# Softmax attention by token tile with unnormalised weights, conv inputs first in the projection, and the whole depthwise convolution on VectorE

## The chip, the cores and the metric

The kernel runs on one NeuronCore of a Trainium2 chip. The metric is the device time of one execution in microseconds (us). Engines: PE is TensorE (matrix products; PEld are its weight loads), DVE is VectorE, ACT is ScalarE, POOL is GpSimd, SP issues most of the DMAs. Each engine runs its own instruction list in order, and the engines wait for one another with semaphores. TensorE is granted one of two clocks, 1.2 or 2.4 GHz; the profile shows it as PEclk 0.50 or 1.00, and a mean of both where a stretch holds both.

## What is computed

Two trunk layers over 640 tokens (128 context tokens, then 512 latent tokens), model width 1024. The change lies in the second (odd) layer's mixer: a projection `z = h @ w_in` to 1792 columns, then a Conformer convolution beside a grouped-query attention, then an output projection of both. Cut to what matters:

```python
u_c, q, k, v = odd_project(h, ...)      # q, k RMS-normalised over 64, rotary on the latent tokens
# conv: val, gate = split(u_c); g = val * sigmoid(gate)
#       depthwise conv of 31 taps over time, + bias, layer norm over 512 channels, silu
# attention: 8 query heads, 2 key/value heads, head dim 64
s = einsum('bqhgd,bkhd->bhgqk', qblk, k) * 64 ** -0.5
p = softmax(s, axis=-1)
o = einsum('bhgqk,bkhd->bqhgd', p, v)
# context queries see the 128 context keys, latent queries 640 keys (128 cached + 512 own)
y = concat([conv_out, o]) @ w_out
```

The layer before it is a recurrent and pooling mixer with a dense SwiGLU, the sub-layer after it routes the tokens to 8 experts; neither is changed.

## The kernel before, in words

Activations lie transposed, channels on partitions and 640 tokens along the free axis. Weights stream from HBM through a ring of four `raw` slots, 256 output columns (a chunk) at a time; SP issues the loads in program order (`load`, and `ring_of`, `MANY` and `landed` keep the count of the loads per slot). ACT copies a chunk to `hi` (rounded, line 700), DVE subtracts to `lo` (line 1727), and PE forms each product in three passes (lines 1116 to 1118).

**Odd projection.** Seven chunks `c` run in the order 0 to 6: two of q, one of k and v, two of the conv values (`vp`), two of the conv gates (`gp`). For each, PE multiplies (`gemm_pair`), DVE takes both halves out of PSUM (`raw_out`, lines 1854 and 1860) and ACT adds the bias in place, with a sigmoid for the gates (line 769). Behind the last chunk DVE multiplies gate and value (line 2092, loop at lines 2088 to 2094), ACT squares q and k (line 907), PE sums them per head (line 1381), DVE and ACT form the root and DVE the reciprocal (line 2118), and five blocks are normalised and rotated in a chain of PE (lines 1398, 1406) and DVE (`qn`, `rope`, lines 2125 to 2139).

**Convolution.** 31 taps for each of four channel tiles, each tap one pass over 655 columns. Three tiles run on DVE in the order of the list `todo` (`taps(n)` issues the next n, line 2105); each tap is waited for before the next is issued (`link`). DVE does 8 of these 93 taps before attention and two in each step of it. The fourth tile runs on POOL, two instructions a tap (lines 2525, 2527), and ends with `c_pool`.

**Attention.** 40 steps `s`, head after head, each with five token tiles (`h, t = s // TT, s % TT`). A step's parts are spread over several passes of each engine's own loop, and that order is written out by hand:
- PE scores q against the keys into PSUM banks 0 to 3 (line 1455 for the context tile, line 1458 for the others, contraction over 64),
- DVE takes the row maximum (line 2164 or 2166) and scales it by -1/8 (line 2167),
- ACT takes exp into `pp` with the sum beside it (line 946),
- DVE takes the reciprocal of the sum (line 2172) and normalises `pp` (line 2173),
- PE transposes the 128-column blocks of `pp` (`turn`, line 1425 or 1428),
- ACT copies four of the blocks to `pt` and DVE the fifth (lines 922, 2180),
- when a head's five steps are done, PE weighs the values: `weigh`, v stationary with 64 columns, `pt` streaming 512 columns (lines 1440, 1441), one of five parts in each of the following steps, into PSUM banks 6 and 7.
The head's result is split to hi by ACT (`head_hi`, lines 928, 929) and to lo by DVE (`head_lo`, lines 2155, 2156). The next head's first `weigh` waits for both (`a_ohi`, `a_olo`).

After attention PE sums the convolution over channels (line 1471, it waits for `c_dve` and `c_pool`), the layer norm follows, and the output projection.

Of the kernel before, what the change touches and what calls it, by code (L numbers as in the profile page):

```python
# [77 lines left out]
MANY = [(ring_of(OIN + c), 3) for c in range(2)] + [(ring_of(OOUT + c), 1) for c in range(4)]  # L78
# [29 lines left out]
def hybrid_trunk_step(nc, a):  # L108

    ctx = ExitStack()  # L110
    with ctx:
# [117 lines left out]
        am = place("am", [P, 4, 2], at=off)  # L229
        off += 32  # L230
# [3 lines left out]
        pt = [place("pt0", [P, 5, TS], at=at_hh), place("pt1", [P, 5, TS], at=at_hl)]  # L234
        ptp = place("ptp", [P, 2, P], at=at_spare)
# [124 lines left out]
        c_pool = sem("c_pool")  # L360
        pchain = sem("pchain")
# [4 lines left out]
        a_norm = sem("a_norm")  # L366
        a_t = sem("a_t")
        a_kept = sem("a_kept")
        a_kept5 = sem("a_kept5")
        a_pv = sem("a_pv")  # L370
# [147 lines left out]
        def _(sp):  # L518
# [85 lines left out]
            for c in range(2):  # L604
                load(OIN + c, q_columns(c))
# [8 lines left out]
            load(OIN + 2, columns(w, 2 * D_A + 512))  # L614
            for c in range(3, 7):
                load(OIN + c, columns(w, (c - 3) * 256))
# [43 lines left out]
        def _(act):  # L660
# [238 lines left out]
            for c in range(7):  # L899
                split_hi(OIN + c + 2)  # L900
                in_place(6 + c, c, z_odd)
# [11 lines left out]
            def kept(s):  # L913

                h, t = s // TT, s % TT
                act.wait_ge(a_t, s + 1)
                if h >= 2:
                    act.wait_ge(a_pv, h - 1)
                if t == 0:
                    act.activation(ptp[:, h % 2, :], ps[:, 4, 0:P], ACT.Copy).then_inc(a_kept, 1)  # L920
                else:
                    act.activation(pt[h % 2][:, 0:4, (t - 1) * P:t * P], ps[:, 4, 0:512].rearrange("p (k c) -> p k c", k=4),
                                   ACT.Copy).then_inc(a_kept, 1)

            def head_hi(h):
                act.wait_ge(a_pv, h + 1)
                r = slice(HD * (h // 4), HD * (h // 4) + HD)
                act.activation(hh[r, 4 + h % 4, 0:TP], ps[r, 7, 0:TP], ACT.Copy)
                act.activation(hh[r, 4 + h % 4, TP:T], ps[r, 6, 0:TS], ACT.Copy).then_inc(a_ohi, 1)

            for s in range(NH * TT + 8):
                if s >= 12 and (s - 2) % TT == 0:
                    head_hi((s - 12) // TT)
# [5 lines left out]
                if s < NH * TT:  # L939
# [3 lines left out]
                    width = P if s % TT == 0 else T  # L943
                    src = ps[:, 2 * (s % 2), 0:P] if s % TT == 0 else ps[:, 2 * (s % 2):2 * (s % 2) + 2, 0:TH]
                    dst = pp[:, s % 2, 0:width] if s % TT == 0 else pp[:, s % 2, :].rearrange("p (a b) -> p a b", a=2)
                    act.activation(dst, src, ACT.Exp, scale=HD ** -0.5, bias=am[:, 1, s % 2:s % 2 + 1],
                                   accum_out=am[:, 2, s % 2:s % 2 + 1]).then_inc(a_exp, 1)
                if 2 <= s < NH * TT + 2:
                    kept(s - 2)

# [163 lines left out]
        def _(pe):  # L1114
# [302 lines left out]
            def turn(s):  # L1417

                pe.wait_ge(a_norm, s + 1)
                if s:  # L1420
                    pe.wait_ge(a_kept, s)
                if s > 1:
                    pe.wait_ge(a_kept5, s - 1 - (s - 1) // TT)
                if s % TT == 0:
                    pe.transpose(ps[:, 4, 0:P], pp[:, s % 2, 0:P], ident).then_inc(a_t, 1)
                    return
                for k in range(5):
# [3 lines left out]
            def weigh(h, k):  # L1431

                r = slice(HD * (h // 4), HD * (h // 4) + HD)
                if k == 0:
                    pe.wait_ge(a_kept, TT * (h + 1))
                    pe.wait_ge(a_kept5, (TT - 1) * (h + 1))
                    if h:
                        pe.wait_ge(a_ohi, h)
                        pe.wait_ge(a_olo, h)
                    pe.matmul(ps[r, 7, 0:TP], vt[:, 0, r], ptp[:, h % 2, :], start=True, stop=True)  # L1440
                last = pe.matmul(ps[r, 6, 0:TS], vt[:, 1 + k, r], pt[h % 2][:, k, :], start=k == 0, stop=k == 4, skip_group_check=True)  # L1441
                if k == 4:
                    last.then_inc(a_pv, 1)
# [3 lines left out]
            for s in range(NH * TT + 7):  # L1447
                if s < NH * TT:
                    h, t = s // TT, s % TT
# [12 lines left out]
                if s >= 7:  # L1462
                    weigh((s - 7) // TT, (s - 7) % TT)

            pe.wait_ge(c_dve, 3)
            pe.wait_ge(c_pool, 1)
# [14 lines left out]
            pe.wait_ge(a_olo, NH)  # L1481
# [231 lines left out]
        def _(dve):  # L1713
# [21 lines left out]
            dve.wait_ge(par_kept, 1)  # L1735
            lam = par[:, 1, LAM:LAM + 8]
# [108 lines left out]
            def raw_out(n, g, c, which):  # L1845
# [3 lines left out]
                bank = 4 * (c % 2)  # L1849
# [232 lines left out]
            dve.wait_ge(gp_pads, 1)  # L2082
            for c in range(7):
                raw_out(6 + c, OIN + c, c, z_odd)
                split_lo(OIN + c + 2)

            for c in range(NC):
                if c % 2 == 0:
                    dve.wait_ge(in_kept, 2 * (6 + 5 + c // 2 + 1))
                for lo_t, hi_t, cond in SEGS:  # L2090
                    p0 = (GC_P, GC_S)[cond]
                    last = dve.tensor_tensor(gp[:, c, p0:p0 + hi_t - lo_t], gp[:, c, p0:p0 + hi_t - lo_t], vp[:, c, lo_t:hi_t], ALU.mult)
                last.then_inc(gp_set, 1)

            conv_w = GC_W - 30
            todo = [(c, j) for c in range(NC - 1) for j in range(C_CONV)]

            def taps(n):
                for c, j in todo[:n]:
                    w = par[:, 2, NC * j + c:NC * j + c + 1]  # L2100
                    if j == 0:
                        dve.wait_ge(gp_set, NC)
# [8 lines left out]
                del todo[:n]  # L2111

# [39 lines left out]
            def head_lo(h):  # L2152
                dve.wait_ge(a_ohi, h + 1)
                r = slice(HD * (h // 4), HD * (h // 4) + HD)
                dve.tensor_tensor(hl[r, 4 + h % 4, 0:TP], ps[r, 7, 0:TP], hh[r, 4 + h % 4, 0:TP].bitcast(F32), ALU.subtract)
                dve.tensor_tensor(hl[r, 4 + h % 4, TP:T], ps[r, 6, 0:TS], hh[r, 4 + h % 4, TP:T].bitcast(F32), ALU.subtract).then_inc(a_olo, 1)

            for s in range(NH * TT + 8):
                if s < NH * TT:
                    dve.wait_ge(a_s, s + 1)  # L2160
                    if s >= 2:
                        dve.wait_ge(a_exp, s - 1)
                    if s % TT == 0:
                        link(dve.reduce_max(am[:, 0, s % 2:s % 2 + 1], ps[:, 2 * (s % 2), 0:P], AX_X))
                    else:
                        link(dve.reduce_max(am[:, 0, s % 2:s % 2 + 1], ps[:, 2 * (s % 2):2 * (s % 2) + 2, 0:TH], AX_XY))  # L2166
                    dve.tensor_scalar(am[:, 1, s % 2:s % 2 + 1], am[:, 0, s % 2:s % 2 + 1], -HD ** -0.5, None, ALU.mult).then_inc(a_max, 1)
                if 1 <= s < NH * TT + 1:
                    u = s - 1
                    width = P if u % TT == 0 else T  # L2170
                    dve.wait_ge(a_exp, u + 1)
                    link(dve.reciprocal(am[:, 3, u % 2:u % 2 + 1], am[:, 2, u % 2:u % 2 + 1]))
                    dve.tensor_scalar(pp[:, u % 2, 0:width], pp[:, u % 2, 0:width], am[:, 3, u % 2:u % 2 + 1], None, ALU.mult).then_inc(a_norm, 1)
                if 2 <= s < NH * TT + 2 and (s - 2) % TT:
                    u = s - 2
                    h, t = u // TT, u % TT
                    dve.wait_ge(a_t, u + 1)
                    if h >= 2:
                        dve.wait_ge(a_pv, h - 1)
                    dve.tensor_copy(pt[h % 2][:, 4, (t - 1) * P:t * P], ps[:, 5, 0:P]).then_inc(a_kept5, 1)  # L2180
                if s >= 12 and (s - 2) % TT == 0:
                    head_lo((s - 12) // TT)
                taps(2)
# [299 lines left out]
        def _(pool):  # L2483
# [33 lines left out]
            pool.wait_ge(gp_set, NC)  # L2517
            pool.wait_ge(par_kept, 1)
            c, conv_w = NC - 1, GC_W - 30
            for j in range(C_CONV):  # L2520
                w = par[:, 2, NC * j + c:NC * j + c + 1]
                if j == 0:
# [143 lines left out]
```

## Time and profile before

| | |
|---|---|
| median of 3 runs | 2182.76 us (2178.67 to 2184.53) |
| the profiled execution | 2183.45 us, span 2181.8 us |
| PE busy | 1896.4 us, 87% of the span |
| DVE busy | 1391.6 us, 64% |
| ACT busy | 780.4 us, 36% |
| POOL busy | 268.7 us, 12% |
| mean granted TensorE clock | 0.913 of full |

The span runs from the first to the last instruction of the program; the profiled execution's own time is 1.65 us more. A row of the timeline gives start, length, engine, line and operation; where several like instructions follow one another they are one row with their count behind an x. Matmuls overlap by their pipeline, so what one takes in a stream is read from start to start. An f32 product appears as two instructions, a transposition as one. Square brackets give the idle time before an instruction and what released it.

### The profile page before, as it was taken

What the parts mean: (1) busy time and instruction counts of PE and PEld (TensorE: products, weight loads), DVE (VectorE), ACT (ScalarE), POOL (GpSimd) and SP (SyncE); (2) the same over time, 40 slices, a digit from 0 to 9 for tenths busy, and PEclk for the clock granted to TensorE, in tenths of its full rate; (3) what the DMA queues carried; (4) which work ended last, traced back from release to release, by engine and by line L of the source; (5) the groups of instructions that cost most, each with busy time, mean ns of one, the idle gap of its engine ahead of it and who ended that gap; (6) DMA issues with size and microseconds to landing.
All of it is one profiled execution on the core that took longest, in us unless ns stands there. A gap on an engine that the chain in (4) does not pass through costs nothing.

```text
span 2181.8 us, 34451 instructions
## 1 busy us (share of the span) xinstructions
PE 1896.4 (87%) x11818; PEld 1676.3 (77%) x11819; DVE 1391.6 (64%) x2732; ACT 780.4 (36%) x1297; POOL 268.7 (12%) x280
## 2 busy tenths in 40 slices
PE   4898899999999999977789767979797898797975
PEld 2694599999999999933336646979687898797974
DVE  1578745678888854389875472448576796684435
ACT  1425333221222223323323332336444565452321
POOL 1001100000000000089300010020101110101021
PEclk9999899999999999956779987989898998898996
DMA  7343224457744424200000132467757898866433
GB/s 225 116 150 121 78 75 121 134 153 231 205 136 125 148 66 138 69 19 3 0 1 10 36 106 80 118 188 211 207 158 208 244 253 242 232 177 174 116 90 129
DMA packets 439501, 288.76 MB, mean 132 GB/s; under 512 B 20858, under 2 KB 428634, under 8 KB 439300
## 3 DMA queue, kind: packets, MB, share of 16 engines
q1 hardware_dynamic: 425124, 248.75, 39.4%
q0 software_dynamic: 12272, 34.50, 5.1%
q10 hardware_dynamic: 1904, 3.13, 0.5%
q8 instruction: 90, 1.47, 0.3%
q14 instruction: 111, 0.91, 0.1%
HBM read 262.86 MB, written 23.47 MB: 131 GB/s over the span
## 4 chain that ended last, share of the span: by engine, by line
PE 73%; DVE 14%; issue 8%; ACT 2%; DMA 1%; ACTq 1%; DVEq 1%; POOL 0%; POOLq 0%
PE ps L1116 15%; PE ps L1117 15%; PE ps L1118 15%; PE ps L1121 11%; PE ps L1122 5%; DVE vp L2105 3%; PE ps L1228 2%; DVE lo L1727 2%; PE ps L1159 1%; PE ps L1441 1%; PE ps L1178 1%; PE ps L1458 1%; DVE am L2166 1%; DVE hot L2320 1%; ACT hi L700 1%
## 5 line engine op out<-in xcount | busy, mean ns | idle before, releaser
L700 ACT ACTIVATE hi<-raw 128x1024 fp32r<-128x1024 f32 (+3 forms) x442 | 397.1, 919 | 512.9 <-PE ps L1118 348.3
L1116 PE MATMUL ps<-h_wide,hi 128*128 128x320 f32 (+1 forms) x1728 | 542.2, 314 | 32.6 <-issue 26.5
L1117 PE MATMUL ps<-h_wide,hi 128*128 128x320 f32 (+1 forms) x1728 | 537.5, 311 | 0.0
L1118 PE MATMUL ps<-h_wide,lo 128*128 128x320 f32 (+1 forms) x1728 | 537.4, 311 | 0.0
L1727 DVE TENSOR_TENSOR lo<-raw,hi 128x1024 fp32r<-128x1024 f32 (+3 forms) x442 | 451.9, 1050 | 48.3 <-ACT hi L700 44.1
L1116 PEld LDWEIGHTS ps<-h_wide,hi 128*128 128x128 f32 x1728 | 327.8, 190 | 35.3 <-issue 33.1
L1121 PE MATMUL ps<-h_wide,hi 128*128 128x256 f32 (+2 forms) x1056 | 294.2, 364 | 61.8 <-issue 54.6
L1117 PEld LDWEIGHTS ps<-h_wide,hi 128*128 128x128 f32 x1728 | 327.4, 189 | 0.4 <-issue 0.2
L1118 PEld LDWEIGHTS ps<-h_wide,lo 128*128 128x128 f32 x1728 | 327.6, 190 | 0.0
L1121 PEld LDWEIGHTS ps<-h_wide,hi 128*128 128x128 f32 x1056 | 210.7, 200 | 68.5 <-issue 52.6
L1122 PE MATMUL ps<-h_wide,lo 128*128 128x128 f32 (+2 forms) x1056 | 258.0, 244 | 0.0
L1122 PEld LDWEIGHTS ps<-h_wide,lo 128*128 128x128 f32 x1056 | 213.4, 202 | 3.0 <-issue 3.0
L1116 PE MATMUL ps<-g_both,hi 128*128 128x320 f32 x528 | 167.2, 317 | 2.6 <-DVE g_both L2033 2.6
L1117 PE MATMUL ps<-g_both,hi 128*128 128x320 f32 x528 | 163.6, 310 | 0.0
L1118 PE MATMUL ps<-g_both,lo 128*128 128x320 f32 x528 | 163.6, 310 | 0.0
L1800 DVE SCALAR_TENSOR_TENSOR acc_ff<-raw,cs,acc_ff 128x256 f32<-128x256 f32 x392 | 157.5, 477 | 0.0
L1121 PE MATMUL ps<-g_both,hi 128*128 128x256 f32 (+2 forms) x528 | 142.4, 351 | 4.4 <-DVE lo L1727 3.5
L1122 PE MATMUL ps<-g_both,lo 128*128 128x128 f32 (+2 forms) x528 | 125.1, 237 | 0.0
L1121 PEld LDWEIGHTS ps<-g_both,hi 128*128 128x128 f32 x528 | 99.7, 189 | 10.2 <-DVE lo L1727 5.0
L859 ACT ACTIVATE tmp<-tmp,bias 128x128 f32<-128x128 f32 (+2 forms) x66 | 28.9, 469 | 217.2 <-DVE tmp L2018 217.1
L1116 PEld LDWEIGHTS ps<-g_both,hi 128*128 128x128 f32 x528 | 99.9, 189 | 3.5 <-DVE g_both L2033 3.1
L1122 PEld LDWEIGHTS ps<-g_both,lo 128*128 128x128 f32 x528 | 100.8, 191 | 0.0
(337 smaller groups left out, 2459.2 us busy)
## 6 DMA issues: line engine op xcount, KB each, us to landing
raw<-in_moe_w_dram SPq DMA_DIRECT2D x160, 512.0 KB, 5.2
raw<-in_w_mod_dram SPq DMA_DIRECT2D x96, 512.0 KB, 4.6
raw<-in_moe_w_dram SPq DMA_DIRECT2D x64, 384.0 KB, 3.5
raw<-in_ff_w_dram SPq DMA_DIRECT2D x40, 512.0 KB, 4.7
raw<-in_moe_w_dram SPq DMA_DIRECT2D x64, 320.0 KB, 3.8
y_rows<-zeros POOLq DMA_DIRECT2D x22, 512.0 KB, 4.5
raw<-in_moe_w_dram SPq DMA_DIRECT2D x32, 256.0 KB, 2.9
raw<-in_ev_w_in_dram SPq DMA_DIRECT2D x12, 512.0 KB, 6.4
```

Source lines behind the costliest of these rows:

```text
L700: act.activation(hi[c % 2][:, parts[h]], raw[slot][:, parts[h]], ACT.Copy).then_inc(hi_done, 1)
L859: last = act.activation(part, part, ACT.Silu, bias=bias[:, 0, 0, cond:cond + 1])
L1116: pe.matmul(out, w_hi, v_hi, start=first, stop=False, skip_group_check=True)
L1117: pe.matmul(out, w_hi, v_lo, start=False, stop=False, skip_group_check=True)
L1118: return pe.matmul(out, w_lo, v_hi, start=False, stop=last, skip_group_check=True)
L1121: pe.matmul(ps[:, bank, 0:2 * width].rearrange("p (a c) -> p a c", a=2), w_hi, both, start=first, stop=False, skip_group_check=True)
L1122: return pe.matmul(ps[:, bank, 0:width], w_lo, both[:, 0], start=False, stop=last, skip_group_check=True)
L1159: last = pe.matmul(ps[0:2, mod_bank(q), 0:256], cs[:, k, :], w[:, k, :], start=k == 0, stop=k == KT - 1, skip_group_check=True)
L1228: last = pe.matmul(ps[:, norm_bank(i) + h, 0:TH], ones[:, :], tmp[:, k % 4, h * TH:(h + 1) * TH], start=k == 0, stop=k == KT - 1, skip_gro ...
L1727: dve.tensor_tensor(lo[c % 2][:, parts[h]], raw[ring_of(c) % 4][:, parts[h]], hi[c % 2][:, parts[h]].bitcast(F32), ALU.subtract).then_inc( ...
L1800: ins = dve.scalar_tensor_tensor(out=out, in0=w[:, k, :], scalar=cs[:, k, c:c + 1], in1=out, op0=ALU.mult, op1=ALU.add)
L2105: ins = dve.scalar_tensor_tensor(out=vp[:, c, 0:conv_w], in0=gp[:, c, j:j + conv_w], scalar=w, in1=vp[:, c, 0:conv_w], op0=ALU.mult, op1=A ...
```

## The change

1. Odd projection: the chunks run in the order `ODD = (3, 5, 4, 6, 0, 1, 2)`: values and gates first, then q, then k and v. The loads follow. Gate times value moves into the loop (`gated`), and DVE does 22 taps between the chunks, 8 more before attention as now, and three in each attention step.
2. Convolution: `todo` holds all four channel tiles (124 taps); POOL's loop goes.
3. Attention: steps go tile by tile, all eight heads of a token tile (`t, h = s // NH, s % NH`). DVE takes the minimum of the scores (q's gain is scaled by -1/8 once at the start, so the scaling is gone), ACT's exp takes it as it is. `pp` isn't normalised: it is transposed as it comes, ACT copies all five blocks, and `weigh` now has `pt` stationary (128 columns) and 64 columns of v streaming, five products a step (one in the context tile), into one bank per tile with tokens on partitions. When a tile's eight heads are done, DVE takes the reciprocals of the eight sums and scales the eight 64-column pieces to `o_rows` (`rows_out`), PE transposes four blocks back (`turn_back`), ACT and DVE split them (`rows_hi`, `rows_lo`).

```diff
-MANY = [(ring_of(OIN + c), 3) for c in range(2)] + [(ring_of(OOUT + c), 1) for c in range(4)]
+ODD = (3, 5, 4, 6, 0, 1, 2)
+MANY = [(ring_of(OIN + ODD.index(c)), 3) for c in range(2)] + [(ring_of(OOUT + c), 1) for c in range(4)]
...
+                    act.activation(pt[:, s % 2].rearrange("p k c -> p (k c)"), ps[:, 4:6, :].rearrange("p a b -> p (a b)")[:, 0:T],
                                    ACT.Copy).then_inc(a_kept, 1)
+            def rows_hi(t):
+                act.wait_ge(a_back, t + 1)
+                act.activation(hh[:, NC:KT, t * P:(t + 1) * P], ps[:, 6 + t % 2, :].rearrange("p (j c) -> p j c", j=NC), ACT.Copy).then_inc(a_ohi, 1)
...
             def turn(s):
-                pe.wait_ge(a_norm, s + 1)
+                pe.wait_ge(a_exp, s + 1)
                 if s:
                     pe.wait_ge(a_kept, s)
...
+            def weigh(s):
+                t, h = s // NH, s % NH
...
+                pe.wait_ge(a_kept, s + 1)
+                if h == 0 and t >= 2:
+                    pe.wait_ge(a_olo, t - 1)
+                tiles = 1 if t == 0 else 5
+                for k in range(tiles):
+                    last = pe.matmul(ps[:, 6 + t % 2, at:at + HD], pt[:, s % 2, k, :], vt[:, k if t == 0 else 1 + k, r], start=k == 0, stop=k == tiles - 1, skip_group_check=True)
+                last.then_inc(a_pvs, 1)
+            def turn_back(t):
+                pe.wait_ge(a_rows, t + 1)
+                for j in range(NC):
+                    last = pe.transpose(ps[:, 6 + t % 2, j * P:(j + 1) * P], o_rows[:, t % 2, j * P:(j + 1) * P], ident)
+                last.then_inc(a_back, 1)
...
-            for s in range(NH * TT + 7):
+            for s in range(NH * TT + 6):
...
                 if 2 <= s < NH * TT + 2:
                     turn(s - 2)
+                if 3 <= s < NH * TT + 3:
+                    weigh(s - 3)
+                if s >= NH + 5 and (s - 5) % NH == 0:
+                    turn_back((s - 5) // NH - 1)
...
-            pe.wait_ge(c_pool, 1)
...
+            dve.tensor_scalar(par[:, 1, QN:QN + 1], par[:, 1, QN:QN + 1], -HD ** -0.5, None, ALU.mult)
...
-            todo = [(c, j) for c in range(NC - 1) for j in range(C_CONV)]
+            todo = [(c, j) for c in range(NC) for j in range(C_CONV)]
...
+            for p in range(7):
+                raw_out(6 + p, OIN + p, ODD[p], z_odd)
+                split_lo(OIN + p + 2)
+                if p in (2, 4):
+                    gated(p - 2)
+                    gated(p - 1)
+                if p >= 2:
+                    taps((4, 7, 4, 7, 0)[p - 2])
...
+            def rows_out(t):
...
+                dve.wait_ge(a_exp, NH * (t + 1))
+                link(dve.reciprocal(am[:, slot, 2, :], am[:, slot, 1, :]))
+                dve.wait_ge(a_pvs, NH * (t + 1))
...
+                for h in range(NH):
...
+                    last = dve.tensor_scalar(o_rows[:, slot, at:at + HD], ps[:, 6 + slot, at:at + HD], am[:, slot, 2, h:h + 1], None, ALU.mult)
+                last.then_inc(a_rows, 1)
...
-                    dve.tensor_scalar(am[:, 1, s % 2:s % 2 + 1], am[:, 0, s % 2:s % 2 + 1], -HD ** -0.5, None, ALU.mult).then_inc(a_max, 1)
+                        dve.tensor_reduce(low, ps[:, 2 * (s % 2):2 * (s % 2) + 2, 0:TH], AX_XY, ALU.min).then_inc(a_max, 1)
-                    dve.tensor_scalar(pp[:, u % 2, 0:width], pp[:, u % 2, 0:width], am[:, 3, u % 2:u % 2 + 1], None, ALU.mult).then_inc(a_norm, 1)
-                    dve.tensor_copy(pt[h % 2][:, 4, (t - 1) * P:t * P], ps[:, 5, 0:P]).then_inc(a_kept5, 1)
+                if s >= NH + 4 and (s - 4) % NH == 0:
+                    rows_out((s - 4) // NH - 1)
+                if s >= NH + 7 and (s - 7) % NH == 0:
+                    rows_lo((s - 7) // NH - 1)
-                taps(2)
+                taps(3)
...
-            for j in range(C_CONV):
-                    pool.tensor_scalar(tmp[:, 3, 0:conv_w], gp[:, c, j:j + conv_w], w, None, ALU.mult).then_inc(pchain, 1)
-                    ins = pool.tensor_tensor(vp[:, c, 0:conv_w], vp[:, c, 0:conv_w], tmp[:, 3, 0:conv_w], ALU.add)
```

## Rows read from the trace of the kernel before

**Rows 1.** The page: granted clock in 40 slices, and the chain by engine

```profile
PEclk9999899999999999956779987989898998898996
...
PE 73%; DVE 14%; issue 8%; ACT 2%; DMA 1%; ACTq 1%; DVEq 1%; POOL 0%; POOLq 0%
```

**Rows 2.** Stretches: length; busy us of PE, PEld, DVE, ACT, POOL; PEclk; DMA

```profile
840.00:924.00 84.00, 84.00 (x572) 83.79 (x570) 25.47 (x53) 25.98 (x49) 0.00 (x0) 1.00 0.27 76
924.00:970.00 46.00, 30.93 (x59) 11.73 (x59) 36.40 (x45) 11.64 (x17) 37.53 (x19) 0.60 0.09 23
970.00:1162.00 192.00, 154.11 (x411) 69.18 (x411) 154.72 (x291) 54.20 (x136) 82.55 (x43) 0.72 0.00 1
```

**Rows 3.** Timeline of PE: attention's first instruction, a step at the lower clock, the channel sums

```profile
969.71 0.79 PE L1455 MATMUL ps<-kf,qf 64*128 64x128 f32 x2 [2.98 <-DVE knew L2150]
...
1045.60 0.66 PE L1440 MATMUL ps<-ptp,vt 128*64 128x128 f32 x2 [3.81 <-DVE h_wide L2156]
...
1047.90 2.50 PE L1458 MATMUL ps<-kk,qf 64*128 64x320 f32 x4
1050.33 1.33 PE L1428 MATMUL ps<-mats,pp 128*128 128x128 f32 x5
1051.59 1.97 PE L1441 MATMUL ps<-pt,vt 128*64 128x512 f32 x2
1053.48 2.50 PE L1458 MATMUL ps<-kk,qf 64*128 64x320 f32 x4
...
1161.62 4.60 PE L1471 MATMUL ps<-vp,ones 128*128 128x128 f32 x16
```

**Rows 4.** Timeline of PE: a step at the full clock

```profile
1061.41 1.34 PE L1458 MATMUL ps<-kk,qf 64*128 64x320 f32 x4
1062.68 0.77 PE L1428 MATMUL ps<-mats,pp 128*128 128x128 f32 x5
1063.37 1.07 PE L1441 MATMUL ps<-pt,vt 128*64 128x512 f32 x2
```

**Rows 5.** Timeline of DVE: before attention, and in its steps

```profile
936.88 0.81 DVE L2115 TENSOR_SCALAR hrs<-ps 10x640 f32<-10x640 f32 x1 [1.72 <-PE ps L1381]
...
970.54 0.29 DVE L2164 TENSOR_REDUCE am<-ps 128x1 f32<-128x128 f32 x1 [0.89 <-PE ps L1455]
...
1061.13 1.83 DVE L2105 SCALAR_TENSOR_TENSOR vp<-gp,par,vp 128x655 f32<-128x655 f32 x2
1062.99 0.82 DVE L2166 TENSOR_REDUCE am<-ps 128x1 f32<-128x640 f32 x1
...
1068.16 0.67 DVE L2156 TENSOR_TENSOR h_wide<-ps,h_wide 64x512 fp32r<-64x512 f32 x1
```

**Rows 6.** Timeline of PE: products of 8 streaming columns in the routing stage

```profile
1273.28 1.04 PE L1520 MATMUL ps<-both,ones 128*128 128x8 f32 x8
...
1274.39 2.09 PE L1520 MATMUL ps<-both,ones 128*128 128x8 f32 x10
```

**Rows 7.** Stretches round changes of the clock, columns as in rows 2

```profile
943.00:963.00 20.00, 19.34 (x28) 7.98 (x28) 14.64 (x17) 0.00 (x0) 19.19 (x10) 0.50 0.00 0
989.00:997.00 8.00, 7.42 (x18) 4.19 (x18) 7.72 (x15) 2.21 (x6) 7.63 (x5) 0.50 0.00 1
...
1056.00:1060.00 4.00, 4.00 (x12) 1.92 (x13) 3.64 (x8) 1.37 (x3) 0.38 (x1) 0.55 0.00 0
1060.00:1064.00 4.00, 4.00 (x18) 1.81 (x16) 3.83 (x10) 0.94 (x3) 0.00 (x0) 1.00 0.01 2
...
1252.00:1256.00 4.00, 2.23 (x13) 0.90 (x12) 3.82 (x7) 3.78 (x8) 0.00 (x0) 1.00 0.00 0
...
1271.00:1274.50 3.50, 3.50 (x34) 3.50 (x33) 3.12 (x19) 1.53 (x4) 1.46 (x3) 1.00 1.03 417
1274.50:1277.00 2.50, 1.99 (x11) 1.89 (x10) 0.37 (x4) 0.00 (x0) 0.00 (x0) 0.52 0.78 318
```

More of the change, by code:

```diff
@@ L602, in q_columns, with odd_columns @@
                      src[:, k:k + 4, e, 2 * c + j, :]) for k in (0, 4) for j in range(2) for e in range(2)]
-            for c in range(2):
-                load(OIN + c, q_columns(c))
+            def odd_columns(c):
+                return q_columns(c) if c < 2 else columns(w, 2 * D_A + 512) if c == 2 else columns(w, (c - 3) * 256)
+            for p in range(2):
+                load(OIN + p, odd_columns(ODD[p]))
             sp.wait_ge(evac, 2 * OIN)
@@ L612, in _ @@
             sp.dma_start(hspread[:, :, :], a["const_hspread"]).then_inc(odd_in, 16)
-            load(OIN + 2, columns(w, 2 * D_A + 512))
-            for c in range(3, 7):
-                load(OIN + c, columns(w, (c - 3) * 256))
+            for p in range(2, 7):
+                load(OIN + p, odd_columns(ODD[p]))
             wo = a["od_w_out"][0]
@@ L897, in z_odd @@
                 return gp[:, m - 10, p0 + lo_t:p0 + hi_t], ACT.Sigmoid
-            for c in range(7):
-                split_hi(OIN + c + 2)
-                in_place(6 + c, c, z_odd)
+            for p in range(7):
+                split_hi(OIN + p + 2)
+                in_place(6 + p, ODD[p], z_odd)
             act.wait_ge(in_kept, 2 * 13)
@@ L1417, in turn @@
             def turn(s):
-                pe.wait_ge(a_norm, s + 1)
+                pe.wait_ge(a_exp, s + 1)
                 if s:
                     pe.wait_ge(a_kept, s)
[L1422 to L1427, printed above, removed]
+                for k in range(1 if s < NH else 5):
@@ L1428, in turn @@
                     last = pe.transpose(ps[:, 4 + k // 4, (k % 4) * P:(k % 4 + 1) * P], pp[:, s % 2, k * P:(k + 1) * P], ident)
                 last.then_inc(a_t, 1)
-            def weigh(h, k):
+            def weigh(s):
+                t, h = s // NH, s % NH
                 r = slice(HD * (h // 4), HD * (h // 4) + HD)
[L1434 to L1443, printed above, removed]
+                at = P * (h % 4) + HD * (h // 4)
+                pe.wait_ge(a_kept, s + 1)
+                if h == 0 and t >= 2:
+                    pe.wait_ge(a_olo, t - 1)
[3 more added lines that the diff above has]
+                last.then_inc(a_pvs, 1)
@@ L1479, in _ @@
                 last.then_inc(l_vmm, 1)
-            pe.wait_ge(a_olo, NH)
+            pe.wait_ge(a_olo, TT)
             for u in (1, 0):
@@ L2111, in taps, with gated @@
                 del todo[:n]
+            def gated(c):
+                dve.wait_ge(in_kept, 2 * (6 + 2 * (c // 2 + 1)))
+                for lo_t, hi_t, cond in SEGS:
+                    p0 = (GC_P, GC_S)[cond]
+                    last = dve.tensor_tensor(gp[:, c, p0:p0 + hi_t - lo_t], gp[:, c, p0:p0 + hi_t - lo_t], vp[:, c, lo_t:hi_t], ALU.mult)
+                last.then_inc(gp_set, 1)
+            dve.wait_ge(gp_pads, 1)
+            for p in range(7):
+                raw_out(6 + p, OIN + p, ODD[p], z_odd)
[5 more added lines that the diff above has]
+                    taps((4, 7, 4, 7, 0)[p - 2])
             taps(4)
```

121 lines of the change are left out of this document (40 added, 81 removed).

## The prediction

> **What bounds the kernel now.** I read the page first: its chain runs 73% through PE and 14% through DVE, and the granted clock, near full elsewhere, sinks to 5 to 7 tenths in slices 17 to 20, about 930 to 1150 us [rows 1]. That is the changed stage, so everything else is left alone. The view of stretches splits it. During the odd projection, 840 to 924 us, PE is busy for all of 84.00 us at the full clock and DVE for 25.47: PE bounds it. From 924 to 970 us normalisation and rotation run at a mean clock of 0.60. In attention, 970 to 1162 us, PE and DVE are each busy some 154 of 192 us, at a mean clock of 0.72 [rows 2]. From the first score product at 969.71 to the first channel sum at 1161.62 it is 191.9 us [rows 3]. That is the figure to be rebuilt.
>
> Inside, the timeline shows two kinds of step. At the lower clock PE runs without a gap, and starts lie 2.43 us (scores), 1.26 (five transpositions) and 1.89 (weighing) apart: 5.58 a step [rows 3]. At the full clock the first two are 1.27 and 0.69 and the weighing about 1.0, some 3.0 in all [rows 4], and DVE comes level: reduction and two taps alone take 0.82 and 1.83 [rows 5]. Between heads PE waits 3.81 us for the split of the result [rows 3]. So **the price of a step hangs on which clock TensorE is granted**, and that is what I work out next.
>
> **The change part by part.**
>
> *Projection order, gating, early taps.* DVE gets 22 taps of some 0.93 (1.86 from the start of two taps to the next instruction [rows 5]) = 20.5 us, and the gating, under a PE stretch in which it is idle for 58 us [rows 2]. The cover holds per chunk too: at most seven taps (6.5 us) follow the split, PE works 84/6 = 14 us on a chunk, and the product needs only the banks of the chunk before last. Were the cover gone, the 20.5 us would be the price. The q loads, eight pieces a chunk, move two places back on SP's queue behind the six small loads, and the value loads move ahead of these; DMA is 27% busy there [rows 2], and the ring still fetches four chunks ahead. Cost 0. Behind the projection the gating goes from DVE's path, but DVE already idles there 1.72 us waiting for PE's head sums [rows 5]. Gain 0; the next late one is PE.
>
> *The fourth channel tile leaves POOL.* POOL's 82.55 us inside attention [rows 2] run beside the rest and end before the channel sums; its 31 taps become 31 x 0.93 = 29 us of DVE. The one-off scaling of q's gain at the start: one tiny instruction, 0 to 0.2, taken as 0.
>
> *Context tile, steps 0 to 7.* DVE bounds it: a 128-column reduction of 0.29 and three taps, 0.33 + 2.79 = 3.12 with the gaps, so 8 x 3.12 = **25.0 us**; PE needs under 1.5 of each.
>
> *Steps 8 to 39, DVE.* 0.86 + 2.79 = 3.65 while taps last (94 are left, so to step 31). The normalising, the scaling of the maximum and the fifth copy are gone.
>
> *Steps 8 to 39, PE.* Scores and transpositions stay. The weighing doesn't: it was one f32 product (two instructions) of 512 columns behind a 64-column weight; it becomes five products, ten instructions, each streaming 64 columns behind a 128-column weight load. The trace before has no such shape. The nearest from below are the products of 8 columns behind a 128-column load: 1.04/8 = 0.13 at the full clock, 2.09/10 = 0.21 at the lower [rows 6]. With so few columns that is the load's own time, so it can't be less. The nearest from above are the transpositions, a 128-column load and 128 columns, 0.25 at the lower clock [rows 3]. I take 0.23, as 64 columns lie midway: 10 x 0.23 = 2.3 us against 1.89 now. If load and stream didn't overlap at all, a stream of 64 columns would add half of a transposition's 0.25: 0.33, a far upper end.
>
> *The clock.* At the start it is the lower one, as through normalisation and rotation, where PE was busy for 19.34 of 20 us with 10-row and 512-column products and got 0.50 [rows 7]. The context tile leaves PE more than half idle. Then PE runs without a gap. Which clock does that bring? Before the weighings began, PE held scores (contraction 64) and transpositions only, was busy 7.42 of 8 us, and stayed at 0.50; in the stretch to 1060 us, 14 us after a restart, it got the full clock back with 512-column weighings in every step [rows 7]. And in the routing stage PE was busy 3.50 of 3.50 us with loads and 8-column products and fell from 1.00 to about 0.5 behind them [rows 7]. So being occupied by weight loads did not hold the clock there. The new step replaces the streaming part of the old one by load-bound products. It is nearest to the stretch of scores and transpositions, and I take **the lower clock for all 32 steps**: 2.43 + 1.26 + 2.3 = 5.99, x 32 = **191.7 us**. PE bounds them; DVE's 3.65 is covered, and so are its extra 2 us for `rows_out` and its wait in `rows_lo`, since PE needs the copy of a step only about 3 us after it can be ready.
>
> *New work per tile.* Five times four transpositions back, 20 x 0.25 = **5.0**. Only the last tile's scaling is bare: nine small DVE instructions of about 0.2 (the 128-column reduction is 0.29 [rows 5]) = **1.8**. The wait between heads (3.81 [rows 3]) goes, because tiles alternate between banks 6 and 7.
>
> *Sum.* 25.0 + 191.7 + 5.0 + 1.8 = 223.5 against 191.9: +31.6. The channel sums, 4.60 at the full clock now [rows 3], start at the lower one and may take up to twice that: +2 (0 to 4.6). Together +33.6 on the profiled execution's 2183.45, which lies 0.7 over the median of the runs: **2217 us**. By the two bounds of the weighing (0.21 and 0.25) it is -6 or +6; with the clock's recovery 2206 to 2227, and I give this case 2198 to 2232.
>
> **The rivals.**
>
> *The clock comes back (faster).* Place: the steps behind the context tile. If PE is granted the full clock, its step is 1.27 + 0.69 + 10 x 0.13 = 3.3 and DVE's 3.65 bounds steps 8 to 31: 24 x 3.65 = 87.6; steps 32 to 39 without taps 8 x 3.3 = 26.4; four hand-overs between tiles, where DVE waits for ACT's split as now, 4 x 3.0; three `rows_out`, 5.4; the last step's chain 7; the context tile 25.0; and some 3 us for each of four returns from the lower clock. Sum 175.4, so -16.5: 2167 (2155 to 2178). It decides at one point: whether the clock rises while PE runs steps of this kind. For it: once up, the clock held with PE busy 2.23 of 4 us [rows 7]. Against it: rows 7's first two stretches. The Trainium skill, "TensorE: Matmul & The Clock Gate" (section "Why this matters for your kernels"), says that a TensorE kept busy without a pause gets its full clock, which here would mean this rival's time. By that rule the trace does not agree: 19.34 of 20 us busy at 0.50 [rows 7].
>
> *In between.* The clock is up in a third of the 32 steps: each saves 2.7, 11 x 2.7 = 30, and the result is no change, about 2185.
>
> *Dearer weighing (slower still).* Load and stream in series, 0.33 each: 320 x 0.10 = +32, about 2249. Against it: transpositions, with as long a load and twice the columns, take 0.25.
>
> *The change doesn't do what it says.* If DVE's taps delayed the projection, it would show as gaps of PE in those 84 us; at most the 20.5 us above, and the sum of a chunk speaks against it.
>
> **How the numbers follow.** Forecast 0.70, dearer weighing 0.06, clock back 0.20, in between 0.04. Changes within 0.3% (6.5 us) are about what a measurement of this kernel can't tell from none: same 0.04, faster 0.20, slower 0.76. The likeliest case's own range is 2198 to 2232; to hold 8 in 10 the range must reach over to the clock's return: 2164 to 2234 holds nearly all of 0.70, over half of 0.20 and the 0.04.
>
> **What would show it.** Right: PEclk near 0.50 from the first score product to the channel sums, a PE without gaps in steps 8 to 39 with starts about 6 us apart, weighing instructions at 0.21 to 0.25 each, DVE idle some 2 us a step waiting for scores, and some 223 us from first score to channel sums. Wrong: PEclk back at 1.00 within the latent tiles and DVE without idle time there, with PE waiting for ACT's copies.

## The result and the profile after

The changed kernel takes 2207.2 us (median, 2205.19 to 2210.63) beside 2183.65 us of the kernel before on the same chip: a ratio of 1.0113, 95% interval 1.0084 to 1.0142. It is slower by 1.1%. The forecast was 2217 us, with 2198 to 2232 as the likeliest case's own range and 2164 to 2234 as the range that was to hold 8 times in 10. The profiled execution took 2205.19 us, its span 2203.6 against 2181.8: 21.8 us more.

The page of the changed kernel: the three lines that answer to [rows 1], and the busy times.

```profile
PE 1946.5 (88%) x12078; PEld 1762.6 (80%) x12079; DVE 1373.4 (62%) x2646; ACT 780.9 (35%) x1286; POOL 148.0 (7%) x219
...
PEclk9999999999999999955557977999898998898996
...
PE 78%; DVE 10%; issue 8%; ACT 2%; DMA 1%; ACTq 1%; DVEq 0%; POOL 0%; POOLq 0%
```

The clock's dip of 5 to 7 tenths has become a flat 5. The chain runs more through PE (78% against 73%) and less through DVE. The stretches, columns as in [rows 2]:

```profile
840.00:924.00 84.00, 82.41 (x561) 82.15 (x559) 47.73 (x85) 25.84 (x49) 0.00 (x0) 1.00 0.28 78
...
992.00:1178.00 186.00, 183.58 (x624) 140.12 (x622) 97.69 (x151) 49.84 (x102) 0.00 (x0) 0.50 0.00 1
```

In the projection DVE works 47.73 us where it worked 25.47, and PE has no gap from it: the 1.6 us in which PE isn't busy lie behind the last product, since the whole stage runs 1.6 us earlier. In the latent steps, 992 to 1178 us, PE is busy for 183.58 of 186 us, half clock throughout, and DVE for only 97.69. The timeline of PE shows the steps, and what answers to [rows 3]:

```profile
927.61 5.75 PE L1384 MATMUL ps<-tmp,hsel 128*10 128x320 f32 x14 [5.19 <-ACT tmp L910]
...
967.43 1.22 PE L1459 MATMUL ps<-kf,qf 64*128 64x128 f32 x4 [2.49 <-DVE knew L2160]
...
987.69 2.50 PE L1462 MATMUL ps<-kk,qf 64*128 64x320 f32 x4
...
1028.48 2.50 PE L1462 MATMUL ps<-kk,qf 64*128 64x320 f32 x4
1030.91 1.33 PE L1426 MATMUL ps<-mats,pp 128*128 128x128 f32 x5
1032.03 2.23 PE L1439 MATMUL ps<-vt,pt 128*128 128x64 f32 x10
1034.19 2.50 PE L1462 MATMUL ps<-kk,qf 64*128 64x320 f32 x4
...
1178.33 1.12 PE L1446 MATMUL ps<-mats,o_rows 128*128 128x128 f32 x4 [1.78 <-DVE o_rows L2172]
1179.23 6.80 PE L1476 MATMUL ps<-vp,ones 128*128 128x128 f32 x16
1187.87 4.76 PE L1482 MATMUL ps<-tmp,ones 128*128 128x128 f32 x16 [1.84 <-ACT tmp L960]
```

From start to start a latent step is 2.43 (scores), 1.12 (transpositions) and 2.16 (weighing): 5.71 us, without a gap. From the first score product to the channel sums it is 1179.23 - 967.43 = 211.8 us against 191.9. The timeline of DVE, the reductions of two context steps, and a latent step:

```profile
985.90 0.29 DVE L2188 TENSOR_REDUCE am<-ps 128x1 f32<-128x128 f32 x1
...
988.91 0.29 DVE L2188 TENSOR_REDUCE am<-ps 128x1 f32<-128x128 f32 x1
...
1042.51 0.82 DVE L2190 TENSOR_REDUCE am<-ps 128x1 f32<-128x640 f32 x1 [2.21 <-PE ps L1462]
1043.25 2.77 DVE L2098 SCALAR_TENSOR_TENSOR vp<-gp,par,vp 128x655 f32<-128x655 f32 x3
```

A context step is 3.01 us. In a latent step DVE waits 2.21 us for scores, so its work costs nothing there. Two more rows of PE, of the kernel before, close the account:

```profile
929.25 7.52 PE L1381 MATMUL ps<-tmp,hsel 128*10 128x320 f32 x20 [5.19 <-ACT tmp L907]
...
1168.06 4.76 PE L1477 MATMUL ps<-tmp,ones 128*128 128x128 f32 x16 [1.84 <-ACT tmp L957]
```

The head sums behind the projection (L1381, L1384) start 1.64 us earlier, which was so already ahead of the projection and is none of the change's doing. From there to the first score it takes 39.82 us against 40.46: -0.64. Most of it is the last wait ahead of the first score, for DVE, which is 2.49 us against 2.98 [rows 3]. It is the same 2.98 in e6_attn, where GpSimd still runs its channel tile at that time, and 2.49 in e5_conv, where it doesn't; so this gain comes from GpSimd's absence and not from the gating. Attention: +19.9. Channel sums to the second sums: 8.64 against 6.44, +2.2, as the first half of them runs at the lower clock. The rest, 2.0 us, lies in later stages that the change doesn't touch; from the second sums to the end the profiles of this document take between 1004.6 us (e6_attn) and 1015.7 us (the changed kernel), so 2 us there say nothing. -1.6 - 0.6 + 19.9 + 2.2 + 2.0 = 21.9, which is the 21.8 of the spans to the rounding.

### The profile page after: what moved, and what is told of

Read it like the earlier page. It is cut to its first block, busy times and chain, and to the rows that moved or that the text cites. A ratio compares the mean times of both kernels' runs of the same rounds, so it can differ in the third digit from the quotient of the medians.

```text
span 2203.6 us, 34777 instructions
## 1 busy us (share of the span) xinstructions
PE 1946.5 (88%) x12078; PEld 1762.6 (80%) x12079; DVE 1373.4 (62%) x2646; ACT 780.9 (35%) x1286; POOL 148.0 (7%) x219
## 4 chain that ended last, share of the span: by engine, by line
PE 78%; DVE 10%; issue 8%; ACT 2%; DMA 1%; ACTq 1%; DVEq 0%; POOL 0%; POOLq 0%
PE ps L1119 15%; PE ps L1120 15%; PE ps L1121 15%; PE ps L1124 12%; PE ps L1125 5%; PE ps L1462 3%; PE ps L1439 3%; PE ps L1231 2%; PE ps L1426 2%; DVE lo L1732 2%; PE ps L1162 1%; PE ps L1181 1%; DVE vp L2098 1%; DVE hot L2332 1%; ACT hi L703 1%
## 5 line engine op out<-in xcount | busy, mean ns | idle before, releaser
L2098 DVE SCALAR_TENSOR_TENSOR vp<-gp,par,vp 128x655 f32<-128x655 f32 x120 | 107.7, 898 | 2.9
```

Of the source, the lines that this page charges most:

```text
L2098: ins = dve.scalar_tensor_tensor(out=vp[:, c, 0:conv_w], in0=gp[:, c, j:j + conv_w], scalar=w, in1=vp[:, c, 0:conv_w], op0=ALU.mult, op1=A ...
```

## The experiments

My theory was that attention by tile holds the clock at its lower level, because its weighings are mostly weight load, and that this alone makes it slower. The rivals: that the steps are simply longer by more instructions whatever the clock; that the convolution's move costs; that something other than the short stream keeps the clock down.

**e1_wide: 128 columns stream behind each load.** The weighing reads the v of both key/value heads in one stream, and the heads are taken alternately from both halves, so that the half that isn't wanted is written over by the next head.

```diff
+ORDER = (0, 4, 1, 5, 2, 6, 3, 7)
-t, h = s // NH, s % NH
+t, h = s // NH, ORDER[s % NH]
...
+                v_flat = vt[:, :, :].rearrange("p a b -> p (a b)")
+                    from_col = P * (k if t == 0 else 1 + k) + HD * (h // 4)
+                    n = P if at + P <= 512 and from_col + P <= 6 * P else HD
-                    last = pe.matmul(ps[:, 6 + t % 2, at:at + HD], pt[:, s % 2, k, :], vt[:, k if t == 0 else 1 + k, r], start=k == 0, stop=k == tiles - 1, skip_group_check=True)
+                    last = pe.matmul(ps[:, 6 + t % 2, at:at + n], pt[:, s % 2, k, :], v_flat[:, from_col:from_col + n], start=k == 0, stop=k == tiles - 1, skip_group_check=True)
```

> The changed kernel, but each weighing streams 128 columns of v instead of 64 behind the same 128-column weight load (both key/value heads; heads in the order 0, 4, 1, 5, 2, 6, 3, 7, so that the half that is not wanted is overwritten by the next head; the last head and one block keep 64 columns). The outputs stay the same. Theory A, the clock: the load of about 0.216 us covers the stream, so a weighing of five products costs 2.2 to 2.5 us at the lower clock, and with the longer streams TensorE is granted the full clock in the latent tiles. Then a latent step falls from 5.7 to about 3.7 us, bound by VectorE's reduction and three taps; the part from the first score product to the channel sums falls from 212 to 150 to 170 us, and the kernel to 2145 to 2165 us, below both. Theory B, the loads themselves bound the step and the clock is not the cause: PEclk stays at 0.50 or its rise buys nothing, 2205 to 2218 us.

2153.75 us (2152.41 to 2161.04), ratio 0.989 [0.9864, 0.9916]: faster than both kernels, by doing more. The timeline of PE of this run:

```profile
1024.26 1.23 PE L1443 MATMUL ps<-vt,pt 128*128 128x128 f32 x10
1025.42 1.34 PE L1466 MATMUL ps<-kk,qf 64*128 64x320 f32 x4
1029.96 1.30 PE L1427 MATMUL ps<-mats,pp 128*128 128x128 f32 x5 [3.20 <-ACT pt L925]
1031.05 2.34 PE L1443 MATMUL ps<-vt,pt 128*128 128x128 f32 x10
1033.32 2.50 PE L1466 MATMUL ps<-kk,qf 64*128 64x320 f32 x4
```

Two things are to be seen. At the lower clock the weighing takes 2.27 us (1031.05 to 1033.32) where 64 columns took 2.16: double the stream costs 5%. So it wasn't the columns that took the time but what comes with each instruction, its load above all (no run here parts the load from a fixed cost of an instruction). And the clock is up at 1024 us: the weighing takes 1.16 there (1024.26 to 1025.42). It falls again behind a pause of 3.20 us, in which PE waits for ACT's copy; so it does at the next hand-over, and for some 3 us at the third, behind a pause of 1.20 us.

**e11_order: the order of the heads alone.** e1_wide changed two things; this run takes the order (the first three lines of the diff) without the width.

> The changed kernel with the head order of e1_wide (0, 4, 1, 5, 2, 6, 3, 7) and nothing else: still 64 columns of v. e1_wide changed two things, the width and the order of the heads. Theory A (the wider stream brought the clock back): granted clock 0.50 through the latent tiles, first score to channel sums 210 to 214 us, 2200 to 2212 us. Theory B (the order did it, as scores of alternating row halves lie closer together): clock up in part of the latent tiles, 2150 to 2190 us.

2205.04 us in one run, and the view of stretches shows

```profile
992.00:1180.00 188.00, 186.91 (x631) 141.99 (x630) 99.54 (x149) 50.43 (x105) 0.00 (x0) 0.50 0.00 1
```

It is the width that brought the clock back; the order does nothing.

**e2_stream, e3_half, e4_loads: added work that nobody reads.** All three leave the changed kernel as it is and put something ahead of the transpositions of each latent step: the first product below in e2_stream, the second in e3_half, the loop of three in e4_loads.

```diff
+                if s >= NH:
+                    pe.matmul(ps[:, 5, P:512], ident, kk[:, 0:384], start=True, stop=True)
+                    pe.matmul(ps[:, 5, P:512], ident[0:HD, :], kk[0:HD, 0:384], start=True, stop=True)
+                    for i in range(3):
+                        pe.matmul(ps[:, 5, P + 8 * i:P + 8 * i + 8], ident, kk[:, 8 * i:8 * i + 8], start=True, stop=True)
                 for k in range(1 if s < NH else 5):
```

> The changed kernel with work added that nobody needs: in each latent step, ahead of the transpositions, one f32 product of contraction 128 with 384 streaming columns into an unused part of a bank. At the lower clock it is 1.3 us, at the full one 0.64. Theory A: the added stream brings the clock back, a step becomes 1.27 + 0.6 + 1.1 to 1.3 + 0.64 = 3.6 to 3.9 us instead of 5.7, and the kernel gets faster with more work: 2150 to 2175 us. Theory B: 32 steps pay 1.3 us more, about 2248 us.

> As e2_stream, but the added product has contraction 64 instead of 128: the same columns and the same duration, half the rows, like the score products. If the clock answers to the stream whatever its rows, the result is that of e2_stream, 2150 to 2175 us; if a product of half the rows counts for less, as the scores seem to, the clock stays at 0.50 and 32 steps pay 1.3 us, about 2248 us.

> As e2_stream, but the added work is three products of 8 columns behind 128-column weight loads (six instructions of about 0.21 us at the lower clock), so nearly the same 1.3 us, almost all of it loads. Theory A: being occupied by loads does not bring the clock back, PEclk stays at 0.50, 32 x 1.3 = 41 us on top, about 2248 us. If any uninterrupted work of TensorE brought it back, it would come out like e2_stream; but the changed kernel already shows an uninterrupted TensorE at 0.50.

e2_stream: 2158.29 us (2148.93 to 2160.32), ratio 0.9888 [0.9857, 0.992]. A step takes 3.73 us with the added product once the clock is up, where the changed kernel's took 5.71 at the lower one, as the timeline of PE shows:

```profile
1059.62 1.34 PE L1464 MATMUL ps<-kk,qf 64*128 64x320 f32 x4
1060.90 0.91 PE L1426 MATMUL ps<-kk,mats 128*128 128x384 f32 x2
...
1063.35 1.34 PE L1464 MATMUL ps<-kk,qf 64*128 64x320 f32 x4
```

e4_loads: 2239.82 us in one run. Here the added products take 1.30 us a step and the clock stays down, in the timeline of PE and in the stretch of its latent steps:

```profile
1099.89 2.50 PE L1465 MATMUL ps<-kk,qf 64*128 64x320 f32 x4
1102.32 1.45 PE L1427 MATMUL ps<-kk,mats 128*128 128x8 f32 x6
1103.62 1.31 PE L1429 MATMUL ps<-mats,pp 128*128 128x128 f32 x5
...
1106.89 2.50 PE L1465 MATMUL ps<-kk,qf 64*128 64x320 f32 x4
...
992.00:1220.00 228.00, 225.25 (x820) 181.81 (x819) 97.89 (x151) 49.85 (x102) 0.00 (x0) 0.50 0.00 1
```

PE is busy for 225.25 of 228 us, at 0.50 to the end. Added streaming takes 49 us off, added loads put 33 us on (41 us from first score to channel sums, 252.8 against 211.8, as 32 x 1.3 would have it; the profile's later stages are shorter by 6 us). So it isn't the number of instructions, nor a PE that is too idle; what differs between the two is whether the added work streams columns or loads weights. That the steps are longer at an equal clock counts for little as well: 5.71 us against the 5.58 of the kernel before at the lower clock [rows 3], 4 us in 32 steps.

e3_half, 2169.47 us in one run, is a miss in one point. I had the added product of contraction 64 in series with the rest, and it isn't, for half of the heads. Its timeline of PE:

```profile
1043.88 2.50 PE L1464 MATMUL ps<-kk,qf 64*128 64x320 f32 x4
1046.17 1.49 PE L1426 MATMUL ps<-kk,mats 64*128 64x384 f32 x2
...
1050.87 0.90 PE L1464 MATMUL ps<-kk,qf 64*128 64x320 f32 x1
1050.89 1.01 PE L1426 MATMUL ps<-kk,mats 64*128 64x384 f32 x1
...
1056.59 0.90 PE L1464 MATMUL ps<-kk,qf 64*128 64x320 f32 x1
```

With heads 0 to 3 the scores lie on rows 0 to 63, as the added product does, and the step is 1050.87 - 1043.88 = 6.99 us. With heads 4 to 7 they lie on rows 64 to 127, both products start within 0.02 us, and the step is 5.72 with the added product for nothing. In stretches of the second kind the clock came back, three times (scores take 1.34 us again by 1026, 1074 and 1108 us); in those of the first kind, two or three steps long each at the lower clock, it didn't. They are too few to tell whether a product of half the rows counts for less.

**e5_conv: projection and convolution alone**, with attention as before (two taps in each step, three in those of the context tile, so that six are left behind the steps, where five were). The diff is against the kernel before.

```diff
-            todo = [(c, j) for c in range(NC - 1) for j in range(C_CONV)]
+            todo = [(c, j) for c in range(NC) for j in range(C_CONV)]
...
-                taps(2)
+                taps(2 + (s % TT == 0))
```

> Attention as in the kernel before; only the new order of the projection, the gating inside it and all four channel tiles on VectorE (8 taps early plus 22 in the projection, two in each attention step, three in the context tile's steps, so that six are left at the end, as five were). Theory A (the convolution's and projection's parts cost nothing and give only the 2.3 us by which the first score came earlier; the loss sits in the attention part alone): 2176 to 2184 us, first score to channel sums 188 to 195 us, granted clock in attention mixed as before (about 0.7). Theory B (the 31 taps taken from GpSimd, 29 us of VectorE, also cost in attention): 2188 to 2205.

2187.92 us (2179.7 to 2192.32), ratio 1.0031 [1.0015, 1.0047]: between the two theories, and right by neither's reason. The first rows are DVE's, of e5_conv; the last is its stretch from first score to channel sums:

```profile
986.57 1.83 DVE L2094 SCALAR_TENSOR_TENSOR vp<-gp,par,vp 128x655 f32<-128x655 f32 x2
989.01 0.55 DVE L2179 TENSOR_SCALAR pp<-pp,am 128x640 f32<-128x640 f32 x1
...
970.87:1172.23 201.36, 170.30 (x409) 75.10 (x409) 150.22 (x300) 54.01 (x134) 0.00 (x0) 0.66 0.00 1
```

and the same of the kernel before, where GpSimd runs its channel tile:

```profile
988.40 2.18 DVE L2105 SCALAR_TENSOR_TENSOR vp<-gp,par,vp 128x655 f32<-128x655 f32 x2
991.20 1.16 DVE L2173 TENSOR_SCALAR pp<-pp,am 128x640 f32<-128x640 f32 x1
...
969.71:1161.62 191.91, 154.02 (x408) 69.09 (x408) 154.72 (x291) 53.93 (x134) 82.83 (x43) 0.72 0.00 1
```

Beside GpSimd two taps take 2.18 us and a normalisation up to 1.16; without it 1.83 and 0.55. The Trainium skill, "SBUF — State Buffer" (section "Who interferes with whom"), says that a VectorE instruction with two SBUF inputs contends with a GpSimd instruction that reads SBUF; a tap has two such inputs, and the rows agree that it slows, by 0.35 us in two taps. The normalisation, which slows too, has only one such tensor as input, so that sentence doesn't cover it. DVE does 9 taps more in less time (150.22 against 154.72 us), and PE's idle time falls from 37.9 to 31.1 us. But PE is busy for 170.30 us instead of 154.02 with the same products, at a mean clock of 0.66 instead of 0.72. What DVE gave, the clock took, and more. The profile is of the slowest of nine runs, but the mean clock of the whole program is lower in all nine (0.907 to 0.912) than in the twelve of the kernel before on the same chip (0.913 to 0.920). Why it is lower I can't tell; that stays open.

**e6_attn: attention by tile alone**, with 64 columns, the projection's order and GpSimd's channel tile of before.

> Attention by token tile as in the changed kernel, with 64 columns of v streaming; projection order and GpSimd's channel tile as in the kernel before. Theory A (the clock at its lower level is the attention part's own): granted clock 0.50 through all latent steps, a step of 5.7 us, first score to channel sums 210 to 214 us, 2202 to 2212 us. Theory B (part of the loss belongs to the convolution's move to VectorE): under 2198 us.

2213.4 us (2207.37 to 2216.02), ratio 1.0154 [1.0133, 1.0176], and the steps 5.71 us at 0.50 as in the changed kernel. The loss is attention's, and by these ratios more than all of it: 1.0154 without the convolution's part and 1.0113 with it, though the two intervals just overlap. The interval from first score to channel sums was 224.5 us in the profile and not 210 to 214, and DVE shows where:

```profile
987.28 0.29 DVE L2187 TENSOR_REDUCE am<-ps 128x1 f32<-128x128 f32 x1
987.49 4.18 DVE L2114 SCALAR_TENSOR_TENSOR vp<-gp,par,vp 128x655 f32<-128x655 f32 x3
991.71 0.29 DVE L2187 TENSOR_REDUCE am<-ps 128x1 f32<-128x128 f32 x1
```

A context step is 4.43 us (987.28 to 991.71) beside GpSimd and 3.01 in the changed kernel (985.90 to 988.91): eight times 1.42 are 11 of the 12.7 us by which attention is longer than in the changed kernel. The two profiled executions are only 2.2 us apart (2207.37 and 2205.19), as e6_attn's later stages came out 11 us shorter there; the comparison of the whole kernels rests on the ratios.

**e7_attnwide: e6_attn with 128 columns.**

> As e6_attn, but 128 columns of v stream behind each load of the weighing. Against e1_wide it tells what the projection order and the convolution on VectorE are worth once the clock is up. Theory A (they are worth only the earlier start, some 2 us): 2150 to 2160 us. Theory B (with the clock up VectorE bounds the steps, and the taps that GpSimd does here shorten it): 2135 to 2150. Granted clock in attention 0.7 to 0.9 by both.

2154.78 us (2154.21 to 2158.25), ratio 0.9887 [0.9866, 0.9907], as e1_wide. With the clock coming back, the convolution's part is worth no more than the measurement of the whole kernel can tell.

**e8_late: e1_wide without DVE's wait at the hand-over.** In e1_wide PE's pause of 3.20 us stands behind DVE, which waits some 2 us for ACT's split (`rows_lo`) ahead of its three taps and the next reduction.

```diff
-                if s >= NH + 7 and (s - 7) % NH == 0:
-                    rows_lo((s - 7) // NH - 1)
                 taps(3)
+                if s >= NH + 7 and (s - 7) % NH == 0:
+                    rows_lo((s - 7) // NH - 1)
```

> e1_wide with the low part of a finished tile (rows_lo) issued behind the three taps of its step and not ahead of them, so that VectorE no longer waits some 2 us for ScalarE at each of four hand-overs between tiles. Theory A (TensorE's pause at the hand-over comes from this wait, and the clock falls behind the pause): the pause of about 3.2 us is gone or under 1 us, the clock stays up longer, 2132 to 2150 us. Theory B (the pause comes from the scaling of the rows and ScalarE's order, not from this wait; or the clock falls without it): 2150 to 2156 us.

2138.25 us (2131.6 to 2142.88), ratio 0.9813 [0.9791, 0.9835]. Timeline of PE at the same hand-over, and the stretch behind the clock's return:

```profile
1025.60 1.34 PE L1466 MATMUL ps<-kk,qf 64*128 64x320 f32 x4
1028.01 0.74 PE L1427 MATMUL ps<-mats,pp 128*128 128x128 f32 x5 [1.07 <-ACT pt L925]
...
1016.00:1104.00 88.00, 76.06 (x471) 58.00 (x469) 73.42 (x108) 37.61 (x77) 0.00 (x0) 1.00 0.00 1
```

The pause is 1.07 us (expected: gone or under 1), no other wait in the stretch is over 1.75, and the clock holds for the whole 88 us, PE being busy for 76 of them. In the changed kernel it was busy for 183.58 of 186 us and had half of it.

**e10_late64: the same reordering in the changed kernel**, with 64 columns.

> The changed kernel with the same reordering of rows_lo as e8_late and nothing else: the weighing streams 64 columns. Theory A (at the lower clock TensorE bounds every step and VectorE has slack, so the order is worth nothing; what e8_late gained over e1_wide is the clock's): 2200 to 2210 us, granted clock 0.50 through the latent tiles. Theory B (the reordering itself saves its 2 us at each hand-over, whatever the clock): 2190 to 2199 us.

2201.95 us in one run; from first score to channel sums 211.8 us, the changed kernel's own figure to a tenth. At the lower clock the order is worth nothing. That doesn't yet say what e8_late gained by the shorter pauses themselves; the stretches from first score to channel sums do, of e1_wide and of e8_late:

```profile
968.76:1132.93 164.17, 138.02 (x668) 104.29 (x669) 120.72 (x183) 54.52 (x124) 0.00 (x0) 0.76 0.01 1
...
968.94:1116.48 147.54, 122.07 (x669) 91.56 (x670) 120.55 (x183) 54.53 (x124) 0.00 (x0) 0.86 0.01 2
```

PE idles for 26.2 us in the first and 25.5 in the second: what the long pauses gave back, shorter waits took. Of the 16.6 us gained, 16.0 are PE's busy time for the same products, at a mean clock of 0.86 instead of 0.76. So e8_late's gain is the clock's.

**e9_two: two taps in the latent steps.** With the clock up, DVE's 0.82 + 2.77 us bound e8_late's steps.

```diff
-                    taps((4, 7, 4, 7, 0)[p - 2])
+                    taps((6, 8, 6, 8, 0)[p - 2])
...
-                taps(3)
+                taps(3 if t == 0 else 2)
```

> e8_late with fewer taps in the latent steps: two in each instead of three (three in the context tile's as before), and six more of them between the chunks of the projection (6, 8, 6, 8 instead of 4, 7, 4, 7). With the clock up, a step of VectorE is then 0.82 + 1.84 = 2.7 us against TensorE's 3.07. Theory A (with the clock up VectorE's 3.55 us bound the steps with taps, and it has room in the projection): 24 steps give back some 0.45 us each, 2122 to 2133 us, and TensorE's waits of 0.42 to 0.47 us for ScalarE's copy are gone. Theory B (the taps are hidden, or the projection pays for the six): 2135 to 2145 us.

2122.14 us (2121.24 to 2123.36), ratio 0.9737 [0.9715, 0.9759]: 2.6% below the kernel before and the best of all. Timeline of PE, and its stretches of projection and latent steps:

```profile
1044.78 1.34 PE L1466 MATMUL ps<-kk,qf 64*128 64x320 f32 x4
...
1047.87 1.34 PE L1466 MATMUL ps<-kk,qf 64*128 64x320 f32 x4
...
840.00:924.00 84.00, 84.00 (x573) 84.00 (x572) 53.84 (x90) 26.56 (x49) 0.00 (x0) 1.00 0.32 85
1016.00:1104.00 88.00, 85.98 (x551) 67.17 (x548) 74.38 (x112) 42.68 (x87) 0.00 (x0) 1.00 0.00 1
```

A latent step is 3.09 us and PE bounds it (over the 88 us it idles for 2.0); the six taps more in the projection cost nothing there. Attention takes 136.4 us, against 211.8 and 191.9.

## Why the prediction was right, point by point

- **The clock.** I took the lower one for all 32 steps, since a PE occupied by loads had not held it in the routing stage [rows 7]. It was 0.50 from the first to the last. The reason is shown, not only the outcome: longer streams brought the clock back (e1_wide, e2_stream), loads didn't (e4_loads), the order of the heads did nothing (e11_order). The rule of the Trainium skill that I had as a rival, "TensorE: Matmul & The Clock Gate" (section "Why this matters for your kernels"), that a TensorE kept busy gets its full clock, doesn't hold for this kernel: 183.58 of 186 us busy at half clock.
- **The step.** Forecast 5.99 us, measured 5.71. Scores were right (2.43). The transpositions are 1.12 and not 1.26, counted to the start of the weighing behind them. The weighing is 2.16 and not 2.3: 0.216 an instruction, where I had taken 0.23 as the middle between 0.21 and 0.25. The middle was the wrong place: e1_wide's 0.227 for 128 columns shows that the columns hardly count, so the value lay near the lower bound, 0.21. These two terms are 32 x 0.28 = 9 of the 11.7 us by which I had attention too long.
- **The context tile.** Forecast 25.0 by DVE's 3.12 a step, measured 3.01 a step. But the latent scores start 20.3 us behind the first (987.69), not 25.0, because PE scores two steps ahead of the transpositions and three ahead of the weighing. I had put the stages end to end: 4.7 us too much, of which about 2 were lost again in waits between the stages.
- **Small terms.** Turn-backs about 0.9 to 1.0 each as forecast, the bare scaling 1.78 (forecast 1.8), channel sums +2.2 (forecast +2). In the projection PE shows no gap from DVE's 22 taps, as forecast; e9_two's 28 cost nothing either. Two terms that weren't in the sum, the stage's earlier start (-1.6) and the later stages (+2.0), cancelled by luck.
- **Missed.** I let GpSimd's 82.55 us run "beside the rest" at no price. They weren't free: two of DVE's taps were a fifth dearer beside them in the kernel before, three were half dearer in e6_attn, and the wait ahead of the first score was 0.49 us longer, where I had put the gain behind the projection at 0. It didn't spoil the sum, because my tap of 0.93 came from a row behind GpSimd's end [rows 5]. Beside attention by tile at the lower clock the convolution's move is thus a gain inside a loss: 11 us of the context tile in the profiles of e6_attn and the changed kernel, 0.4% by their ratios, whose intervals just overlap. By itself it was a small loss (e5_conv, 0.3%).
- **The rivals.** "Dearer weighing" fell with the 0.216 an instruction, "in between" with the 0.50 in every latent step, and "the change doesn't do what it says" with a projection without gaps. "The clock comes back" fell for this kernel, but its sum for what would follow, 2155 to 2178 us, is near what more streaming gave (2154 in e1_wide, 2158 in e2_stream), and it named the hand-overs where e1_wide then lost its clock.

## What to carry to other kernels

A step of many products with few columns behind a full weight load had the price of its instructions and their loads here, not of its columns, and it also ran at half clock however busy TensorE was; read the granted clock of the stage, not the busy share, before calling it bound. Where that is so, try more columns behind each load, even ones that nobody needs: here 5% more in the weighing at the same clock took over 2% off the whole kernel. Once the clock is up, look for the pauses behind which it falls and for the engine that bounds next: that order of work took 2154 us to 2138 and then 2122. And compare kernels by repeated runs: stages that nobody touched differed by 11 us between two profiles here.

## What was not expected of the hardware

- Useless work made the kernel faster: an added product of 384 columns a step, 2207 to 2158 us.
- Two products of contraction 64 on different halves of the rows start 0.02 us apart and run together (e3_half, 5.72 against 6.99 us). The Trainium skill, "TensorE: Matmul & The Clock Gate" (section "Why this matters for your kernels"), says that such products run at the same time; the trace agrees.
- DVE slows beside GpSimd: three taps 4.18 us against 2.77, and a context step 4.43 against 3.01.
- Taking GpSimd's channel tile away made DVE faster and the kernel slower by 0.3%, as the clock was then lower (e5_conv: PE idle 6.8 us less, busy 16.3 us more).
